# Routed experts: the order of the router's loads and sums, one sum of two attention maps, and the bias ahead of the modulation sums

### Which function is being tuned?

```python
mod = (jax.nn.silu(c) @ w_ada + b_ada)        # 12 rows of gains and shifts per layer

def attend(qb, keys, vals):                   # two softmax maps, one of them scaled by lam
    s = jnp.einsum('bqhmd,bkhmd->bhmqk', qb, keys).astype(F32) * scale
    pm = jax.nn.softmax(s, axis=-1)
    a = pm[:, :, 0] - lam * pm[:, :, 1]
    return jnp.einsum('bhqk,bkhv->bqhv', a, vals)

# routed_moe: 16 experts in 4 groups, 2 chosen for each token, from
#   sigmoid(tokens @ router_w), with router_b added for the choice alone
```

### What was edited?

In `mod_tensor` the matmul that adds the bias goes first, and for units 0 to 5 the wait for the copied sums stands between the two matmuls. In the attention one reduction takes the maxima of both maps, and both score matmuls signal once. Mixing no longer scales the second map by itself: one operation adds the unnormalized maps with a factor made of their sums, and the first map's reciprocal is applied when the values leave PSUM. In `routed` the router's weights are asked for before the second block's inputs, and the matmuls that sum the logits move to half of the chunks' count among the transposes (place 2 instead of 4 in the first layer, place 1 instead of the end in the second).

```diff
--- before.py
+++ after.py
@@ -656,12 +656,15 @@
                           j == js[0] and c < 4, j == js[-1] and c > 3, skip_group_check=True)
             last.then_inc(used.sem, 1)
             yield
-        pe.wait_ge(*mod_taken(u))
+        if u > 5:
+            pe.wait_ge(*mod_taken(u))
         pe.wait_ge(*(mod_in_second(4) if u == 1 else mod_in(mod_loads[u + 1] - 1)))
         if u:
             pe.wait_ge(*mod_done(u - 1))
-        mm(whole[0:12, :], KC[:, C_SUM:C_SUM + 12], sums, True, False)
-        mm(whole[0:12, :], KC[0:6, C_REP:C_REP + 12], br, False, True).then_inc(mod_summed.sem, 1)
+        mm(whole[0:12, :], KC[0:6, C_REP:C_REP + 12], br, True, False)
+        if u < 6:
+            pe.wait_ge(*mod_taken(u))
+        mm(whole[0:12, :], KC[:, C_SUM:C_SUM + 12], sums, False, True).then_inc(mod_summed.sem, 1)
         yield
 
     def mod_vector(u):
@@ -1369,7 +1372,7 @@
     aT = [room("weights_T", 512, 16128 + 512 * i) for i in range(2)]
     small_top[0] = 392
     sts = [small(8) for _ in range(4)]
-    ss = small(16)
+    ss, inv = small(16), small(32)
     scored, maxed = S.new("scored", "pe"), S.new("maxed", "dve")
     exped, mixed = S.new("exped", "act"), S.new("mixed", "dve")
     turned, valued = S.new("turned", "pe"), S.new("valued", "pe")
@@ -1397,8 +1400,8 @@
                 pe.wait_ge(*exped(u - 2))
             for m in range(2):
                 pr = slice(64 * m, 64 * m + 64)
-                mm(bank(2 * (u % 2) + m)[:, 0:nk], QA[pr, h, qi * P:(qi + 1) * P], KA[pr, h, k0:k0 + nk],
-                   True, True).then_inc(scored.sem, 1)
+                last = mm(bank(2 * (u % 2) + m)[:, 0:nk], QA[pr, h, qi * P:(qi + 1) * P], KA[pr, h, k0:k0 + nk], True, True)
+            last.then_inc(scored.sem, 1)
 
         def turn(u):
             nk = keys_of(u // 4)[1]
@@ -1450,19 +1453,17 @@
             nk, st = keys_of(u // 4)[1], sts[u % 4]
             if u > 3:
                 dve.wait_ge(*turned(u - 4))
-            for m in range(2):
-                dve.wait_ge(*scored(2 * u + m))
-                vs.add(dve.tensor_reduce(st[:, m:m + 1], bank(2 * (u % 2) + m)[:, 0:nk], AX.X, ALU.max))
-            dve.wait_ge(*vs.now)
+            dve.wait_ge(*scored(u))
+            vs.settle(dve.tensor_reduce(st[:, 0:2], two(bank(2 * (u % 2), 2))[:, :, 0:nk], AX.X, ALU.max))
             dve.tensor_scalar(st[:, 0:2], st[:, 0:2], -0.125, None, ALU.mult).then_inc(maxed.sem, 1)
 
         def mix(u):
             nk, st = keys_of(u // 4)[1], sts[u % 4]
             a0, a1 = (Pm[m][u % 4][:, 0:nk] for m in range(2))
             dve.wait_ge(*exped(u))
-            vs.settle(dve.reciprocal(st[:, 4:6], st[:, 2:4]))
-            vs.settle(dve.tensor_scalar(a1, a1, st[:, 5:6], lam, ALU.mult, ALU.mult))
-            dve.scalar_tensor_tensor(out=a0, in0=a0, scalar=st[:, 4:5], in1=a1,
+            vs.settle(dve.reciprocal(inv[:, 2 * u:2 * u + 2], st[:, 2:4]))
+            vs.settle(dve.tensor_scalar(st[:, 5:6], inv[:, 2 * u + 1:2 * u + 2], st[:, 2:3], lam, ALU.mult, ALU.mult))
+            dve.scalar_tensor_tensor(out=a0, in0=a1, scalar=st[:, 5:6], in1=a0,
                                      op0=ALU.mult, op1=ALU.add).then_inc(mixed.sem, 1)
 
         def take(u):
@@ -1476,7 +1477,9 @@
         def keep(u):
             if u % 4 == 3:
                 dve.wait_ge(*valued(u))
-                dve.tensor_copy(YB[:, u // 4, :], bank(6 + u // 4 % 2)).then_inc(y_taken.sem, 1)
+                first = inv[:, 2 * u - 6:2 * u + 2].rearrange("p (h m) -> p h m", m=2)[:, :, 0:1]
+                dve.tensor_tensor(h4(YB[:, u // 4, :]), h4(bank(6 + u // 4 % 2)), first.to_broadcast([P, 4, P]),
+                                  ALU.mult).then_inc(y_taken.sem, 1)
 
         dve.wait_ge(*sub_in(0))
         staggered(16, maxima, None, mix, take, keep)
@@ -1504,8 +1507,7 @@
         meet(eng)
     S.retire(1, sq_summed, sq_rooted, sub_in)
     S.retire(8, even_taken, odd_taken)
-    S.retire(16, maxed, exped, mixed, turned, valued)
-    S.retire(32, scored)
+    S.retire(16, maxed, exped, mixed, turned, valued, scored)
     S.retire(4, y_taken)
 
 
@@ -1626,6 +1628,8 @@
             pool.wait_ge(*rw_set(0))
             pool.dma_start(rw3[:, :, 0:16], I["router_w"].rearrange("(c p) e -> p c e", p=P)).then_inc(rw_in.sem, 16)
             pool.dma_start(rb, to_all(I["router_b"], 16)).then_inc(rb_in.sem, 16)
+            if layer:
+                second_inputs_gpsimd()
             pool.wait_ge(*placed_(0))
             pool.wait_ge(*row_made(2 * nch - 1))
             if zeroed:
@@ -1647,15 +1651,13 @@
             last.then_inc(parts_made.sem, 1)
             for t in range(2 * nch):
                 c, g = divmod(t, 2)
-                if t == 4:
+                if t == nch // 2:
                     route_sums()
                 if t > 5:
                     pe.wait_ge(*row_made(t - 6))
                 for j in range(4):
                     last = pe.transpose(bank(2 + t % 6)[:, j * P:(j + 1) * P], HT[:, 4 * g + j, c * P:(c + 1) * P], ident)
                 last.then_inc(row_turned.sem, 1)
-            if nch == 2:
-                route_sums()
             pe.wait_ge(*chosen(0))
             b = bank(1)[:, 128:128 + N + 16]
             mm(b, KC[:, C_LT:C_LT + P], M, True, False)
@@ -2582,7 +2584,6 @@
     x2_in, cw_in, ssd_in = S.new("x2_in", "pool_q", 16), S.new("conv_in", "pool_q", 16), S.new("ssd_in", "pool_q", 16)
 
     def second_inputs_gpsimd():
-        after_meeting(pool, met[pe].n)
         pool.dma_start(X[:, 2:4, :], I["ctx_2"][0].rearrange("(c p) d -> p c d", p=P)).then_inc(x2_in.sem, 16)
         pool.dma_start(cwr[0:60, :], I["conv_w_2"][0].rearrange("k (c p) -> (k c) p", p=P)).then_inc(cw_in.sem, 16)
         pool.dma_start(cwr[60:80, :], I["conv_b_2"][0].rearrange("(c p) -> c p", p=P)).then_inc(cw_in.sem, 16)
@@ -2597,7 +2598,6 @@
         sp.wait_ge(*mod_out(5))
         sync_pieces(moe1 + NS, end1)
 
-    second_inputs_gpsimd()
     wide_ring_sync()
     mod_there, fg_there, fg = routed(1, xc, 64, None, (end1, moe2))
 
```

### What did one profiled run look like?

How to read it: one execution, slowest core, us unless ns; L and a number is a source line. 1 busy time by engine, 2 the same in 40 slices (tenths; PEclk the granted TensorE clock), 3 DMA queues, 4 the chain that set the end, 5 groups by cost and what they waited for, 6 DMA issues and landing times.

```text
span 2927.8 us, 30546 instructions
## 1 busy us (share of the span) xinstructions
PE 2364.9 (81%) x12425; PEld 1449.3 (50%) x12425; DVE 1263.2 (43%) x1980; ACT 976.1 (33%) x1540; POOL 109.8 (4%) x179
## 2 busy tenths in 40 slices
PE   5977787679999999698497777759989978777676
PEld 3733665568888887443232222228767662222222
DVE  2466548569999998354200000024574341000001
ACT  3344313268878886233100000025354340000000
POOL 1010300010000000200100000000000000000000
PEclk9978798889999999799699999978999989999998
DMA  9278730189999996664699999973103429999997
GB/s 354 91 256 322 264 128 1 63 304 392 393 396 391 395 381 236 246 244 165 250 397 398 401 402 401 405 268 115 58 1 135 172 97 370 409 409 409 409 409 285
DMA packets 247398, 821.56 MB, mean 281 GB/s; under 512 B 11107, under 2 KB 11273, under 8 KB 246992
## 3 DMA queue, kind: packets, MB, share of 16 engines
q1 hardware_dynamic: 226688, 753.88, 67.0%
q0 software_dynamic: 14432, 45.54, 4.5%
q10 hardware_dynamic: 6128, 20.07, 1.7%
HBM read 781.56 MB, written 37.90 MB: 280 GB/s over the span
## 4 chain that ended last, share of the span: by engine, by line
PE 56%; DMA 26%; DVE 10%; ACT 3%; issue 3%; SPq 1%; POOL 1%; DVEq 0%; PEldq 0%; ACTq 0%; POOLq 0%
PE PS L255 53%; DMA ring<-in_moe_w_up 9%; DMA ring<-in_w_e_up 5%; DMA ring<-in_w_e_down 3%; DMA ring<-in_moe_w_gate 3%; DMA ring<-in_w_e_gate 2%; DVE hgrn L986 1%; PE PS L1850 1%; DMA ring<-in_moe_w_down 1%; DMA ring<-in_ada_w 1%; DVE hgrn L978 1%; SPq L392 1%; PE PS L568 1%; DVE SM L1455 0%; DMA row<-YP,DST 0%
## 5 line engine op out<-in xcount | busy, mean ns | idle before, releaser
L428 DVE TENSOR_TENSOR cut<-ring,cut 128x1024 fp32r<-128x1024 f32 x492 | 584.3, 1221 | 252.9 <-ACT cut L420 241.0
L420 ACT CAST cut<-ring 128x1024 fp32r<-128x1024 f32 x492 | 508.8, 1053 | 345.2 <-PE PS L255 317.7
L255 PE MATMUL PS<-cut,xeT 128*128 128x512 f32 x1536 | 366.2, 395 | 3.3 <-DVE cut L428 3.2
L255 PEld LDWEIGHTS PS<-cut,xeT 128*128 128x128 f32 x1536 | 286.8, 189 | 68.3 <-DVE cut L428 6.3
L255 PE MATMUL PS<-ring,hidT 128*64 128x512 f32 (+1 forms) x1024 | 237.7, 613 | 76.5 <-DMA ring<-in_w_e_down 38.5
L255 PE MATMUL PS<-ring,xeT 128*64 128x512 f32 x1024 | 238.8, 614 | 66.1 <-DMA ring<-in_moe_w_gate 33.8
L255 PE MATMUL PS<-ring,XE 128*32 128x512 f32 x1008 | 228.4, 608 | 66.2 <-DMA ring<-in_w_e_up 41.4
L255 PE MATMUL PS<-cut,parts 128*128 128x512 f32 x864 | 213.7, 410 | 27.8 <-DVE cut L428 18.1
L255 PE MATMUL PS<-parts,cut 128*128 128x512 f32 x864 | 204.6, 396 | 3.6 <-DVE cut L428 3.6
L255 PEld LDWEIGHTS PS<-cut,parts 128*128 128x128 f32 x864 | 170.3, 198 | 72.5 <-issue 17.2
L255 PEld LDWEIGHTS PS<-ring,xeT 128*64 128x64 f32 x1024 | 76.0, 140 | 227.1 <-issue 166.8
(11 more groups left out here) (545 smaller groups left out, 2471.1 us busy)
## 6 DMA issues: line engine op xcount, KB each, us to landing
ring<-in_moe_w_gate SPq DMA_DIRECT2D x64, 2048.0 KB, 12.9
ring<-in_moe_w_up SPq DMA_DIRECT2D x64, 2048.0 KB, 12.1
ring<-in_moe_w_down SPq DMA_DIRECT2D x64, 2048.0 KB, 12.4
ring<-in_w_e_up SPq DMA_DIRECT2D x32, 2048.0 KB, 23.5
ring<-in_w_e_down SPq DMA_DIRECT2D x32, 2048.0 KB, 23.6
ring<-in_w_e_gate SPq DMA_DIRECT2D x31, 2048.0 KB, 23.6
ring<-in_ada_w SPq DMA_DIRECT2D x24, 2048.0 KB, 9.8
ring<-in_w_in SPq DMA_DIRECT2D x13, 2048.0 KB, 7.7
```

Source lines behind the costliest of these rows:

```text
L255: return pe.matmul(o, l, r, start=start, stop=stop, **kw)
L420: act.copy(self.bufs[i % len(self.bufs)][0], w).then_inc(self.high.sem, 1)
L428: dve.tensor_tensor(low, w, high.bitcast(F32), ALU.subtract).then_inc(self.low.sem, 1)
```

### How fast was the old version?

| quantity | before |
|---|---|
| time, median of 3 (lowest to highest) | 2930.85 us (2930.51 to 2931.28) |
| profiled execution: its time, its span | 2929.26 us, 2927.8 us |
| busy: TensorE, VectorE, ScalarE, GpSimd | 2364.9, 1263.2, 976.1, 109.8 us |
| chain of waits: TensorE, DMA, VectorE | 56%, 26%, 10% of the span |

### Did it help?

New time over old: 0.9969, so close to no change.

| quantity | before | changed |
|---|---|---|
| median of 10 runs (lowest to highest) | 2929.93 us (2926.16 to 2936.40) | 2920.85 us (2914.81 to 2925.57) |
| ratio, 95% interval | | 0.9969 (0.9959 to 0.9978) |
| profiled execution: its time, its span | 2929.26, 2927.8 us | 2914.81, 2913.3 us |

The change is faster by 9.1 us (2929.93 - 2920.85). The forecast was 2912 us, 19 us less, with a range from 2904 to 2920.

What follows compares the result with a forecast made beforehand. The prediction took short serial chains in four stages between TensorE's long stretches as the bound. Modulation 4.5, attention 6, first routing 0.5 and second routing 8 summed to 19 us, so 2912 us, range 2904 to 2920.

Steps and rivals of the forecast that it cites:

- Modulation, forecast 4.5 us: Four matmul pairs VectorE waits for: bias matmul ahead leaves half of 2.00 us, about 4 x 1.0 us, perhaps 5.
- Attention, forecast 6 us: 16 units: one-column operation saves 0.31 us each, 5.0 us; one reduction instead of two under 0.1 us each; together about 6.
- the mechanism: Attention: VectorE paces the 16 units, and a pass over a whole map, 479 ns, becomes an operation on one column.
- First layer's routing, forecast 0.5 us: First layer's router: logits' sums move ahead of two groups of transposes, under 1 us; counted as 0.5 us.
- Second layer's routing, forecast 8 us: Second layer's router: weights first 7 us, earlier sums about 2.4 us, scatter loses perhaps 1.5 us; about 8 us net.
- the first steps: Second layer's routing: router's weights first take 7 us off, sums ahead of three transpose groups about 2.4 us more.
- the price of the scatter: Second layer's routing: scatter starts about 9 us earlier while weights still fill the ring, losing perhaps 1.5 us.
- this is all passed on: Second layer's experts: the about 8 us net is all passed on because the ring is full when they start.
- The slower end: First layer's experts, TensorE-paced for some 570 us: 4% lower granted clock costs 23 us, about 2935 us; slower, chance 0.02.

### Why the forecast of 19 us was too large

The main cause of the measured gain of 9.1 us is the router's part and the attention's part. Put alone into the kernel before, the first took 5.3 us off (ratio 0.9982, 0.9973 to 0.9991) and the second 4.4 us (0.9985, 0.9976 to 0.9994). Both gave less than forecast, and the modulation's part, forecast to save 4.5 us, saved nothing: alone it made the kernel slower by 4.7 us (1.0016, 1.0004 to 1.0029), and beside the other two, 9.1 against 5.3 + 4.4, it gave nothing that the intervals would show. In the profiles of the kernel before and the changed one the attention gave 3.8 us of 6 and the second layer's routing 5.9 of 8; with the 4.5 of the modulation that is 8.8 of the 9.9 us that the forecast had too much.

The three parts alone add up to 5.0 us of gain, 4.1 less than the change gave. Their intervals, each some 3 us to either side, would cover that. In the profiles 2.4 us of it are seen in the output projection behind the attention, 55.1 us instead of 57.5 only where attention and modulation are both changed; why it takes both is open.

- **Modulation, forecast 4.5 us: the wrong step, and the largest.** The forecast took the pair of matmuls in the chain, 2.00 us each time, and halved it. In the scan TensorE takes its matmuls in program order, and the bias matmul stands behind scan matmuls of the same turn. They themselves wait for VectorE, so it starts just as the copy ends: VectorE's four waits were 9.37 us before and 10.37 after, and the last three of them 2.08 us each before and 1.96 in most profiles with the new order, not half. With the bias issued one turn earlier the four were 5.96, which shows that it was the turn. Even then the scan took at most 1.35 us less, which is under its differences from profile to profile; that a shorter wait shortens the scan by as much, which the forecast took too, is not shown.

  In the front, where nothing stands between, the bias did go ahead (VectorE's wait 2.08 us before, 1.19 in the changed kernel), and 1.0 us was won in the changed kernel's profile. But in three of the four profiles with the new order the granted clock fell to its lower level (1.2 GHz) within about a microsecond of the landing of the last weight piece, before it or after it, and its sixteen matmuls took 3.0 to 3.6 us instead of 1.92. Before that TensorE had waited 2.7 to 3.5 us for the piece; with the old order, and with waits of 2.4 to 3.1 us, it kept 2.4 GHz in three of three. The Trainium skill's page "TensorE: Matmul & The Clock Gate" (section "HAM oscillation — how this bites in real kernels") tells of matmuls that start cold behind a wait for DMA; the 3.37 us at a granted clock of 0.59 with the modulation alone agree. It did not happen each time: the changed kernel, and the same kernel with two weight pieces held back some 1400 us later, both waited 3.50 us, and one kept 2.4 GHz while the other fell. So the order of the two matmuls does not decide it by itself, and whether it takes part is open. In the second layer's windowed attention the loss is steadier: the output projection took 31.32 us in all four profiles with the new order and 29.63 in all three with the old one, at a granted clock of 0.57 instead of 1.00 in one stretch of 4 us. In the profile with the modulation alone, front, scan and windowed attention are 0.9, 2.9 and 1.1 us longer than before; the scan and the front differ by as much between profiles of like order, so how the 4.7 us divide, and why the clock falls, stays open.
- **Attention, forecast 6 us: the mechanism held, the size did not.** VectorE did pace the units, and the pass over a map went. The operation that replaces it, on one column with two factors read from SBUF, took 273 ns where 169 had been taken over from one on two columns with a constant: 16 x (479 - 273) ns is 3.3 us instead of 5.0. The one reduction saved 1.0 us (16.2 to 15.2), and the multiply at the end did cost like the copy it replaced (682 ns, 684 before). Of the 4.3 us of VectorE's time the stage gave 3.8: between 455.7 and 462.8 us the chain now runs mostly on TensorE. The stage went from 49.43 to 45.66 us.
- **First layer's routing, forecast 0.5 us:** 0.7 us, by the time from the end of the attention's output projection to the start of the last scatter's transfer (44.42 us before, 43.68 with the routing alone). That step held.
- **Second layer's routing, forecast 8 us: the first steps held, the price of the scatter did not.** The router's weights came 7.7 us earlier against the projection's end (7 forecast), and the sums 3.5 us earlier against the logits (2.4 forecast). The scatter then started 11.1 us earlier (9 forecast). It was priced at 1.5 us of loss for meeting the weight stream and lost 5.4: its last transfer took 9.49 us instead of 4.06, at a DMA share of 1.03 instead of 0.57 to 0.74. With two weight pieces of 2 MB held back it took 4.07 again, but the next load took 7.62 us instead of 3.33, and the total could not be told from the change's (0.9972 against 0.9969). The bytes have to be moved before the experts start or soon after; asked for earlier, the scatter lost the idle DMA engines it had. The Trainium skill's page "DMA: Bandwidth & Descriptors" (section "Issuing engines are not separate DMA queues") says that transfers started from different engines run on the same 16 DMA engines and interleave; GpSimd's scatter beside SyncE's weights, 4.06 to 9.49 us, agrees. From the end of the output projection to the first expert's matmul the routing took 50.25 us before and 44.37 after. That this is all passed on held: from there to the start of the layer's last weight load are 458.9 us before and 459.5 after.
- **The slower end, a lower clock in the first layer's experts, did not come:** from their first to their last piece in the chain 565.29 us in both profiles.

The profiled executions of the two kernels differ by 14.5 us, 5.4 more than the medians. Of this 2.9 us lie in the entry to the second block, whose code stays as it was: 85.2 us in the profile before against 81.7 to 82.3 in all six others, of which two lack the modulation's part, two the attention's and two the routing's. They belong to that one execution.

### What carries over to other kernels?

A transfer that is asked for earlier must be priced at the DMA share of the new moment, not of the old one: look at the share in the stretch it moves into, and at what its bytes push aside. An instruction put ahead of a wait gains only if the engine gets to it earlier, so look at what stands before it in that engine's program order and what that waits for. And time the parts of a change by themselves: here one of the three, forecast to give 4.5 us, gave none, and alone it cost 4.7.

### What was not expected of the hardware?

A one-column VectorE operation with two factors from SBUF took 273 ns, one on two columns with a constant 169 ns. Time won in front of a landing did not always stay free of cost: the sixteen matmuls on the last piece took 1.92 us at a granted clock of 1.00 and 3.64 at 0.50, behind waits of the same 3.50 us and the same instructions. And some 4 us into the output projection behind the two-map attention the granted clock was 1.00 instead of 0.73 with attention and modulation both changed; that projection took 55.1 us in all three profiles with both and 57.5 in the four others.
